# The sample tokens' S5 step moved from the end of the even mixer into the second half's jobs

**Profiler page.** One profiled execution on the slowest core, in us unless ns is written; L12 is line 12 of the kernel. 1 busy time (PEld: TensorE's weight loads), 2 busy tenths in 40 slices (PEclk: granted clock), 3 DMA queues, 4 the chain that ended last, 5 costly groups with the idle time before them and its releaser, 6 DMA issues.

```text
span 1863.8 us, 32433 instructions; the slowest of 8 cores (1845.7 to 1863.8 us)
## 1 busy us (share of the span) xinstructions
PE 1591.0 (85%) x9891; PEld 899.6 (48%) x9967; DVE 1101.7 (59%) x2142; ACT 955.2 (51%) x2168; POOL 66.6 (4%) x169
## 2 busy tenths in 40 slices
PE   2778667989999896889999588999989876999995
PEld 1545345434444342334444455566656433666664
DVE  7766571486532635776632578665265468876445
ACT  5636224765533425765532476565443377766433
POOL 2000000000100000000100000000000000001000
PEclk9998866999999998999999798999999988999998
DMA  9211113315770095225760621649106722246202
GB/s 165 40 20 24 32 46 106 68 35 104 114 131 1 6 202 116 46 37 93 124 121 1 218 49 23 112 92 169 27 1 143 177 77 52 42 88 128 51 6 92
DMA packets 44190, 148.21 MB, mean 80 GB/s; under 512 B 12305, under 2 KB 12521, under 8 KB 35607
## 3 DMA queue, kind: packets, MB, share of 16 engines
q0 software_dynamic: 16160, 93.89, 28.5%
q1 hardware_dynamic: 27863, 52.24, 10.2%
HBM read 223.47 MB, written 18.07 MB: 130 GB/s over the span
## 4 chain that ended last, share of the span: by engine, by line
PE 61%; DVE 19%; DMA 7%; issue 7%; ACT 5%; SPq 1%; DVEq 1%; ACTq 0%; POOLq 0%
PE bank L950 16%; PE bank L927 13%; PE bank L932 13%; DVE arena L743 4%; DMA arena<-w_gu 3%; PE bank L874 3%; DVE arena L745 3%; DMA arena<-gsd 2%; PE bank L1182 2%; PE bank L1597 2%; PE bank L1581 1%; DVE arena L796 1%; DVE arena L763 1%; DMA gsd<-arena 1%; PE bank L699 1%
## 5 line engine op out<-in xcount | busy, mean ns | idle before, releaser
L927 PE MATMUL bank<-arena 128*128 128x512 bf16 (+2 forms) x1747 | 347.2, 340 | 17.8 <-DMA arena<-w_gu 9.2
L932 PE MATMUL bank<-arena 128*128 128x512 bf16 (+2 forms) x1745 | 348.4, 342 | 12.0 <-DVE arena L1018 11.0
L950 PE MATMUL bank<-arena 128*128 128x344 bf16 (+2 forms) x1748 | 318.1, 337 | 0.6
L796 DVE SCALAR_TENSOR_TENSOR arena<-arena,bank 128x512 f32<-128x512 f32 (+2 forms) x160 | 93.0, 582 | 266.0 <-PE bank L950 217.3
L927 PEld LDWEIGHTS bank<-arena 128*128 128x128 bf16 x1760 | 172.8, 99 | 158.1 <-issue 24.1
L932 PEld LDWEIGHTS bank<-arena 128*128 128x128 bf16 x1760 | 173.7, 99 | 151.4 <-issue 17.9
L1027 DVE SCALAR_TENSOR_TENSOR arena<-arena 128x512 f32<-128x512 f32 (+2 forms) x220 | 141.7, 644 | 163.3 <-ACT arena L994 163.1
L950 PEld LDWEIGHTS bank<-arena 128*128 128x128 bf16 x1760 | 172.2, 98 | 134.4
L989 ACT COPY arena<-bank 128x512 f32<-128x512 f32 (+2 forms) x220 | 110.0, 500 | 220.8 <-PE bank L927 220.8
L711 ACT CAST arena<-arena 128x512 bf16<-128x512 f32 (+2 forms) x160 | 84.7, 529 | 238.9 <-DVE arena L796 223.3
L874 PE MATMUL bank<-arena 128*128 128x512 bf16 (+2 forms) x636 | 136.4, 357 | 30.3 <-ACT arena L1206 23.4
(11 more groups left out here) (255 smaller groups left out, 1795.8 us busy)
## 6 DMA issues: line engine op xcount, KB each, us to landing
arena<-w_gu POOLq DMA_DIRECT2D x44, 1024.0 KB, 9.8
arena<-w_dn POOLq DMA_DIRECT2D x32, 704.0 KB, 17.2
arena<-gsd SPq DMA_DIRECT2D x48, 263.0 KB, 7.3
arena<-xp SPq DMA_DIRECT2D x16, 512.0 KB, 13.3
arena<-w_inc POOLq DMA_DIRECT2D x8, 1024.0 KB, 14.3
yp<-arena SPq DMA_DIRECT2D x16, 512.0 KB, 3.5
gsd<-arena SPq DMA_DIRECT2D x16, 263.5 KB, 7.0
arena<-gsd SPq DMA_DIRECT2D x16, 262.8 KB, 8.7
```

The costliest lines, as they stand in the source:

```text
L796: dve.scalar_tensor_tensor(x, x, ALPHA, bank((tag, m))[:, :n], ALU.mult, ALU.add).then_inc(*S.res(tag, m))
L927: ins = pe.matmul(gb[:, :n], sv[:, k, j * 128:(j + 1) * 128], XB[:, k, c0:c0 + n], start=k == 0, stop=k == 7)
L932: ins = pe.matmul(ub[:, :n], sv[:, k, 256 + j * 128:256 + (j + 1) * 128], XB[:, k, c0:c0 + n], start=k == 0, stop=k == 7)
L950: ins = pe.matmul(bk, WDN[:, m, k * 128:(k + 1) * 128], HID[:, k, c0:c0 + n], start=k == 0, stop=k == NH - 1)
```

**Starting point.**

| what | value |
|---|---|
| time, median of 3 runs | 1869.12 us |
| profiled execution: its time, its span on the slowest core | 1865.32 us, 1863.8 us |
| spans of the eight cores | 1845.7 to 1863.8 us |
| busy share: TensorE, VectorE, ScalarE | 85%, 59%, 51% |
| 260 to 280 us (jobs 4 to 7): TensorE, VectorE, ScalarE busy; granted clock | 13.44, 16.50, 12.75 of 20 us; 0.50 |
| 280 to 300 us: the same; share of the DMA engines | 11.46, 2.18, 4.36 of 20 us; 0.50; 0.78 |
| 300 to 310 us: the same without DMA | 10.00, 6.42, 6.67 of 10 us; 0.84 |
| 310 to 325 us: the same | 12.12, 0.43, 7.59 of 15 us; 0.55 |
| 325 to 335 us: the same | 9.95, 0.33, 8.41 of 10 us; 1.00 |

**Computes.**

```python
def _s5(u, s0, ...):
    bu = jnp.einsum('gpc,btgc->btgp', b_bar, ug)
    if s0 is not None:                      # sample tokens
        bu = bu.at[:, 0].add(lam_bar[None] * s0)
    ...
    _, s = lax.associative_scan(_scan_combine, (a, bu), axis=1)
    y = jnp.real(jnp.einsum('gcp,btgp->btgc', c_mat, s)).reshape(bn, t, D_A) + d_skip * uf
    g = jax.nn.gelu(y)
    out = g * jax.nn.sigmoid(g @ glu_w + glu_b)
    return out, s[:, t - 1]                 # the new states are outputs
```

**Modification.** The states of the sample tokens are loaded as rows (token and block of groups) on all 128 partitions, three transfers in place of eight, and earlier. TensorE turns them by eight transposes of 128 x 128 ahead of job 6's products; the step's products stand between jobs 4 and 5, the turn of the results and of the new states after job 5's outputs, and only the sample tokens' small GLU is left after the jobs, ahead of the second half's GLU. A product with a shift matrix puts the inputs on the partitions that let `BM` serve in place of a copied part of it. VectorE's part comes after job 4 and after job 5's next modulation. Four of the eight x rows are sent once job 7's input products are done, into buffers of their own; the other four after the last job. The wait for the stores of the new states moves from the projection to ScalarE's GLU.

```diff
-    S0T = [view(BMS_W, [NS, 16, 128]), view(CM2_W, [NS, 16, 128])]
-    S0W = [view(BM_W, [NS, 16, 128]), view(X32_W, [NS, 16, 128])]
-    SNT = view(STG_W, [NS, 32, 128])
-    BM7 = view(U_W, [16, 32, 128], BF16)
-    K_ = Region(X32_W + 2048)
-    US = K_.take([16, 512], BF16)
-    S0B = K_.take([128, 512], BF16)
+    S0 = view(XST_W + 256, [128, 4, 192])
+    TQ = [view(XST_W + 512, [128, 4, 128]), view(SIG_W, [128, 4, 128])]
+    SNT = view(SIG_W, [128, 4, 128])
+    S0B = view(SIG_W + 512, [128, 4, 128], BF16)
+    US = view(SIG_W + 768, [16, 512], BF16)
+    USP = VNT[:, 8, :]
+    Y32S = VT
+    K_ = Region(XST_W + 256)
     G32S = K_.take([128, 4, NS])
     GABS = K_.take([128, 4, NS], BF16)
     SIGS = K_.take([128, 4, NS])
-    assert K_.w <= U_W
-    K_ = Region(UT_W)
-    TQ = [K_.take([128, 32, NS]) for _ in range(2)]
-    SNS = K_.take([128, 32, NS])
-    Y32S = K_.take([NS, 512])
-    assert K_.w <= SIG_W
+    assert K_.w <= XST_W + 512
+    SHIFT = view(E_.w, [16, 128], BF16)
+    assert E_.w + 64 <= ARENA_WORDS
...
+    XROWS0 = [view(w, [128, 1024]) for w in (BM_W, BM_W + 1024, BMS_W, BMS_W + 1024)] + XROWS[0:4]
...
+        sre = D["sare"].rearrange("s (q g n) -> (s q) g n", q=8, g=4)
+        sim = D["saim"].rearrange("s (q g n) -> (s q) g n", q=8, g=4)
+        sp.wait_ge(*S.xt[1, 8, 0])
+        sp.dma_start(out=S0[:, :, 0:64], in_=sre).then_inc(*S.s0_in.dma(0))
+        sp.dma_start(out=S0[:, :, 64:128], in_=sim).then_inc(*S.s0_in.dma(1))
+        sp.dma_start(out=S0[:, :, 128:192], in_=sre).then_inc(*S.s0_in.dma(2))
         sp.wait_ge(*S.vn[1, 8])
         sp.dma_start(out=D["sbv"][:, :], in_=VN).then_inc(*S.sbv_out.dma(0))
         sp.wait_ge(*S.yb[1, 1, 3])
         sp.dma_start(out=YMD[:, 4:8, 0:1024], in_=YB1).then_inc(*S.ym_out.dma(0))
         sp.wait_ge(*S.yb[1, 2, 3])
         sp.dma_start(out=YMD[:, 4:8, 1024:NCOL], in_=YBS).then_inc(*S.ym_out.dma(1))
+        sp.wait_ge(*S.xss[0])
+        sp.wait_ge(*S.xj[1, 7])
+        sp_load_x(sp, 0, 0, 4)
+        sp.wait_ge(*S.snt[0])
+        sp.dma_start(out=D["sars"].rearrange("s (q g n) -> (s q) g n", q=8, g=4), in_=SNT[:, :, 0:64]
+                     ).then_inc(*S.sn_out.dma(0))
+        sp.dma_start(out=D["sais"].rearrange("s (q g n) -> (s q) g n", q=8, g=4), in_=SNT[:, :, 64:128]
+                     ).then_inc(*S.sn_out.dma(1))
+        sp.wait_ge(*S.fs[1])
         sp.wait_ge(*S.yj[1, 7])
-        sp.dma_start(out=BM7, in_=BM[112:128, :, :]).then_inc(*S.bm7_in.dma(0))
-        sp.wait_ge(*S.fs[1])
-        sre = D["sare"].rearrange("s (g n) -> s g n", g=32)
-        sim = D["saim"].rearrange("s (g n) -> s g n", g=32)
-        sp.wait_ge(*S.bm7_in[0])
-        for h in range(2):
-            g = slice(16 * h, 16 * h + 16)
-            sp.dma_start(out=S0T[h][:, :, 0:64], in_=sre[:, g, :]).then_inc(*S.s0_in.dma(h, 0))
-            sp.dma_start(out=S0T[h][:, :, 64:128], in_=sim[:, g, :]).then_inc(*S.s0_in.dma(h, 1))
-            sp.dma_start(out=S0W[h][:, :, 0:64], in_=sim[:, g, :]).then_inc(*S.s0_in.dma(h, 2))
-            sp.dma_start(out=S0W[h][:, :, 64:128], in_=sre[:, g, :]).then_inc(*S.s0_in.dma(h, 3))
-        sp_load_x(sp, 0)
+        sp_load_x(sp, 0, 4, 8)
...
+        pe_sample_states(pe)
         pe_yt(pe, 1, 0)
         pe_xj(pe, 1, 6)
         pe_yj(pe, 1, 4)
+        pe_sample_block(pe)
         pe_yt(pe, 1, 1)
         pe_xj(pe, 1, 7)
         pe_yj(pe, 1, 5)
+        pe_sample_turn(pe)
         pe_yt(pe, 1, 2)
         pe_yj(pe, 1, 6)
...
-    def pe_sample(pe):
+    def pe_sample_states(pe):
+
+        pe.wait_ge(*S.gtok[0])
         bk = take_e(pe, ("us",), "us", (0,))
         for g in range(32):
             ins = pe.matmul(bk[:16, g * NS:(g + 1) * NS], AS[:, g * 16:(g + 1) * 16], identb[:NS, :NS], start=True,
                             stop=True)
         ins.then_inc(*S.usm(0))
-        for w, tiles in ((0, S0T), (1, S0W)):
-            bk = take_bank_at(pe, w, ("s0", w), "sns", (0,))
-            for h in range(2):
-                pe.wait_ge(*S.s0_in[1, 3])
-                for gi in range(16):
-                    g = 16 * h + gi
-                    ins = pe.transpose(bk[:, g * NS:(g + 1) * NS], tiles[h][:, gi, :], ident[:NS, :NS])
+        pe.wait_ge(*S.s0_in[2])
+        for w in range(2):
+            bk = take_e(pe, ("s0", w), "tq", (w,))
+            for gi in range(4):
+                ins = pe.transpose(bk[:, gi * 128:(gi + 1) * 128], S0[:, gi, 64 * w:64 * w + 128], ident)
             ins.then_inc(*S.s0t(w))
-    def pe_sample_out(pe):
+    def pe_sample_block(pe):
+
         pe.wait_ge(*S.us[0])
-        pe.wait_ge(*S.bm7_in[0])
-        bk = take_bank_at(pe, 2, ("xss",), "sns", (0,))
-        for g in range(32):
-            ins = pe.matmul(bk[:, g * NS:(g + 1) * NS], BM7[:, g, :], US[:, g * NS:(g + 1) * NS], start=True, stop=True)
-        ins.then_inc(*S.xss(0))
+        bk = take_e(pe, ("usp",), "usp", (0,))
+        pe.matmul(bk, SHIFT, US, start=True, stop=True).then_inc(*S.uspm(0))
         pe.wait_ge(*S.s0b[0])
-        bk = take_bank_at(pe, 3, ("yss",), "ye_s", (0,))
+        bk = take_e(pe, ("yss",), "ye_s", (0,))
         for g in range(32):
             yo = bk[:NS, g * 16:(g + 1) * 16]
             pe.matmul(yo, US[:, g * NS:(g + 1) * NS], TOEP[0:16, g, 0:16], start=True, stop=False)
-            ins = pe.matmul(yo, S0B[:, g * NS:(g + 1) * NS], CM1[:, g, 0:16], start=False, stop=True)
+            ins = pe.matmul(yo, S0B[:, g % 4, :].rearrange("p (s q) -> p s q", q=8)[:, :, g // 4], CM1[:, g, 0:16],
+                            start=False, stop=True)
         ins.then_inc(*S.yss(0))
+        pe.wait_ge(*S.usp[0])
+        bk = take_e(pe, ("xss",), "sns", (0,))
+        for g in range(32):
+            ins = pe.matmul(bk[:, g * NS:(g + 1) * NS], BM[:, g, :], USP[:, g * NS:(g + 1) * NS], start=True, stop=True)
+        ins.then_inc(*S.xss(0))
+
+    def pe_sample_turn(pe):
+        pe.wait_ge(*S.ye_s[0])
         bk = take_e(pe, ("yts",), "gl_s", (0,))
-        pe.wait_ge(*S.ye_s[0])
         for m in range(4):
             ins = pe.transpose(bk[:, m * NS:(m + 1) * NS], Y32S[:, m * 128:(m + 1) * 128], ident[:NS, :NS])
         ins.then_inc(*S.yts(0))
-        bk = take_e(pe, ("zs",), "sg_s", (0,))
+        pe.wait_ge(*S.sns[0])
+        bk = take_e(pe, ("snt",), "snt", (0,))
+        for gi in range(4):
+            ins = pe.transpose(bk[:, gi * 128:(gi + 1) * 128], TQ[0][:, gi, :], ident)
+        ins.then_inc(*S.sntm(0))
+
+    def pe_sample_glu(pe):
         glv = GLW.rearrange("p (k n) -> p k n", k=4)
         pe.wait_ge(*S.gbf_s[0])
+        bk = take_e(pe, ("zs",), "sg_s", (0,))
         for m in range(4):
             for k in range(4):
                 ins = pe.matmul(bk[:, m * NS:(m + 1) * NS], glv[:, k, m * 128:(m + 1) * 128], GABS[:, k, :],
                                 start=k == 0, stop=k == 3)
         ins.then_inc(*S.zms(0))
-        pe.wait_ge(*S.sns[0])
-        for q in range(8):
-            bk = take_e(pe, ("snt", q), "snt", (q,))
-            for gi in range(4):
-                ins = pe.transpose(bk[:NS, gi * 128:(gi + 1) * 128], SNS[:, 4 * q + gi, :], ident)
-            ins.then_inc(*S.sntm(q))
     def pe_even(pe):
         pe.wait_ge(*S.identb[0])
...
         pe_setup(pe)
         pe_half0(pe)
         pe_half1(pe)
-        pe_sample(pe)
+        pe_sample_glu(pe)
+        pe_glu(pe, 1)
         pe.wait_ge(*S.fs[1])
         bk = take_e(pe, ("fst",), "fst", (0,))
         pe.transpose(bk[:32, 0:128], ZINIT, ident).then_inc(*S.fst_tr(0))
-        pe_glu(pe, 1)
-        pe_sample_out(pe)
...
-        act_gl(act, 1, 0)
-        act_ye(act, 1, 4)
-        act_gl(act, 1, 1)
-        act_ye(act, 1, 5)
-        act_gl(act, 1, 2)
-        act_ye(act, 1, 6)
-        act_ye(act, 1, 7)
-        act_gl(act, 1, 3)
-
-    def act_sample(act):
         act.wait_ge(*S.usm[0])
         act.copy(US, bank(("us",))[:16, :]).then_inc(*S.us(0))
         act.wait_ge(*S.s0t[0])
-        act.copy(S0B, bank(("s0", 0))).then_inc(*S.s0b(0))
-
-    def act_sample_out(act):
+        act.copy(S0B, r4(bank(("s0", 0)))).then_inc(*S.s0b(0))
+        act_gl(act, 1, 0)
+        act_ye(act, 1, 4)
+        act.wait_ge(*S.uspm[0])
+        act.copy(USP, bank(("usp",))).then_inc(*S.usp(0))
         act.wait_ge(*S.yss[0])
         act.copy(Y32S, bank(("yss",))[:NS, :]).then_inc(*S.ye_s(0))
+        act_gl(act, 1, 1)
+        act_ye(act, 1, 5)
         act.wait_ge(*S.yts[0])
         act.activation(G32S, bank(("yts",))[:, 0:4 * NS].rearrange("p (a b) -> p a b", a=4), AF.Gelu_apprx_tanh
                        ).then_inc(*S.gl_s(0))
         act.wait_ge(*S.gl_s[0])
         act.copy(GABS, G32S).then_inc(*S.gbf_s(0))
-        act.wait_ge(*S.zms[0])
-        for m in range(4):
-            ins = act.activation(SIGS[:, m, :], bank(("zs",))[:, m * NS:(m + 1) * NS], AF.Sigmoid,
-                                 bias=colP(PC["glub"] + m))
-        ins.then_inc(*S.sg_s(0))
-        act.wait_ge(*S.s0t[1])
```

(78 more changed lines are left out.)

**Estimate beforehand.** The prediction took a chain through the even mixer's tail, not any engine's load, to bound the core: 1869 - 31.5 + 11 + 4 = 1852.5 us. It forecast 1853 us, 8 times in 10 between 1842 and 1862 us.

**Outcome.** Run time went down by 0.79%.

The changed kernel takes 1853.18 us (median of 4 runs, 1852.50 to 1856.22) against 1868.74 us for the kernel before in the same comparison: a ratio of 0.9921, 95% interval 0.9908 to 0.9933. The profiled execution took 1856.22 us, with spans of 1831.2 to 1854.7 us; the median core of the two dies went from 1853.2 and 1855.6 us to 1838.8 and 1841.6 us.

The account below looks back on a forecast made before the run.

Parts of the forecast that it names:

- 14.2 us ahead of the second half's GLU: Mixer's tail, after the last job: loading sample states and 64 small transposes delay the GLU; removing this saves 14.2 us.
- 17.3 us behind it: Behind the second half's GLU: sample block, its turn, small GLU and 32 transposes delay x transposes; removing them saves 17.3 us.
- 11 us among the jobs: Given back: sample work ahead of job 7's input products delays modulation 10 us; the last addition brings it to 11 us.
- 4 us in the tail: Given back: last sigmoid, sample gate and x copies' wait keep about 3.5 us after the GLU, the small GLU 0.6 us.
- The sample step was put at 268 us: TensorE's queue: the sample block starts near 268 us, once VectorE's sample products after job 4 free its banks.
- Job 7's modulation, put at 279 us: VectorE: job 7's input products end near 279 us, so its modulation starts 10 us late, against 269.16 us before.
- The prediction's rival: Bank waits put sample work between jobs in full series, 25 us instead of 11; late x rows add 7: 1873 us; no separate chance.

**Why the prediction was right.**

**The total.** 1853 us was forecast and 1853.18 us measured. The chain through the mixer's tail that the prediction followed is the one that got shorter. Its sum took two stretches out of the mixer's tail, 14.2 us ahead of the second half's GLU (states loaded and turned) and 17.3 us behind it (the sample step, its small GLU and the turn of the new states), and gave back 11 us among the jobs and 4 us in the tail. The traces show 17.1 us gained at the start of the output projection (331.99 to 314.89 us) where the sum said 16.5 us.

**Two terms were off and cancelled.** That the total fits so closely is luck. The jobs' last product on VectorE starts 14.1 us late (291.02 instead of 276.90 us), not 11. The sample step was put at 268 us in TensorE's queue and stands at 270.73 us, since VectorE first waits 2.07 us for job 6's input products and then needs 1.02 us for the first of two sample products, which in the kernel before took 0.69 us; only behind it, at 269.29 us, do job 4's output products start in TensorE's queue, and behind these the step. Job 7's modulation, put at 279 us, starts at 282.69 us. In the other direction, the 4 us kept in the tail did not appear: the small GLU fits into TensorE's wait for the last GELU cast, and behind the GLU the x transposes start after 0.11 us and take the same 6.99 us as before; only the GLU is 0.6 us longer (9.54 instead of 8.95 us). ScalarE's copies of the turned rows, from 309.92 us on, follow closely enough not to hold TensorE up. The jobs' last product in the kernel before:

```profile
276.90 0.68 DVE L2298 TENSOR_TENSOR arena<-arena 128x512 bf16<-128x512 f32 x1
```

**The main cause is another part of the change than the sum credited.** The sum booked the gain to moving work off the tail and under the jobs. The main cause is that the sample work itself became shorter: with the states as rows on 128 partitions, the way from their load to the x transposes takes 26.4 us instead of 45.7 us, though nothing of it is moved under the jobs. Given that layout, the runs show that the move is worth nothing measurable. With the step put back behind the jobs the kernel took 1852.3 us (ratio to the kernel before 0.9927, interval 0.9911 to 0.9944); with the states' load and turn put back there as well it took 1850.81 us (0.9924, 0.9904 to 0.9944), against 0.9921 (0.9908 to 0.9933) for the whole change; with the x rows sent only after the last job, 1853.49 us (0.9919, 0.9900 to 0.9937). The x transposes tell the same: by the median of the eight cores they start at 323.1 us before, at 306.2 us after the change, at 306.6 us with the step put back and at 303.4 us with the load and turn put back as well. What stays in the version with everything late is the states as rows on all 128 partitions, with the shift product that replaces a copy of a part of `BM`, and the step ahead of the GLU instead of behind it. The 26.4 us of its chain run from 278.06 to 304.50 us, the 45.7 us of the kernel before from 279.24 to 324.95 us, each on its slowest core. Lines of the kernel before that the division rests on, from its chain:

```profile
279.24 3.03 DMA arena<-arena
282.35 0.35 SPq L1508
...
307.61 0.89 PE bank L1777 x32
...
316.93 1.28 ACT L1997
```

The 19.3 us divide so; 0.5 us of it are gaps between the parts:

| part of the tail | before, us | as rows, all late, us |
|---|---|---|
| states' transfers, from the first issue (before, with the copy of `BM`) | 11.9 (279.24 to 291.14) | 4.8 (278.06 to 282.86) |
| turn of the states | 6.98, 64 small transposes | 1.94, 8 full ones |
| the step's products | 7.9 (307.61 to 315.55) | 9.1 (284.80 to 293.86, with the shift) |
| outputs to the end of the small GLU, less the turn of the new states | 3.95 (315.55 to 319.50) | 1.46 (293.86 to 296.41, less 1.09) |
| turn of the new states | 5.45, 32 transposes | 1.09, 4 transposes |
| the second half's GLU | 8.95 | 7.99 |

The transfers and both turns are 16.5 us of the 19.3 (7.1 + 5.0 + 4.4). Of the transfers' 7.1 us, 3.1 us (279.24 to 282.35) are the copy of `BM` and the wait for it, which the shift product spares and not the rows; so 13.4 us are the layout's own. No run shows how much of the last transfer's 5.33 us in the kernel before is owed to the x rows, which are sent right behind it from 286.17 us on. The line of the small GLU, 2.5 us, is an effect of the order: 1.28 us of it is a table load (at 316.93 us) that the sample tokens' GELU needed behind the GLU, whose sigmoids had gone before, and that does not occur ahead of it; and ScalarE's copy of the step's outputs now runs beside TensorE's products for the new states. Layout and order were not run one without the other, so this division rests on the trace; that neither the early load, nor the place between the jobs, nor the early x rows is needed is shown by runs.

**Why the move gains nothing.** It trades one wait for another. The step's products are in series with the end in both places: behind the jobs they stand in the chain, and with 62 of the 64 left out among the jobs the kernel took 1846.61 us and the GLU started 6.3 us earlier. Among the jobs they stand in TensorE's queue ahead of job 7's input products, the outputs of jobs 5 to 7 and the turns of jobs 2 to 7, and after them ScalarE still has three rounds of GELU and cast to do. Taking away VectorE's 8.43 us wait for job 7's input products, by putting these ahead of the step (and VectorE's last addition for the new states behind job 6), gave 1849.29 us and a GLU only 3.1 us earlier: VectorE finished 6.5 us earlier, and then ScalarE set the end. The prediction's rival, bank waits in full series for 25 us and late x rows for 7 us, did not occur: 13.5 us were lost among the jobs, and no row was late. Whether the move would have gained with the states still on 16 partitions was not run.

**What stays open.** By the median of the eight cores the x transposes start 16.9 us earlier (323.1 to 306.2 us), but the median spans of the two dies are only 14.4 and 14.0 us shorter. The 2 to 3 us between are lost behind the mixer and were not traced to a cause; nor was it traced why the 2.8 us that the x transposes start earlier with everything put back do not show in the ratio.

The Trainium skill's page "DMA: Bandwidth & Descriptors" (Rules for kernel authors) advises to join many small transfers into one large one and calls transfers under 64 KB mostly overhead. The trace agrees in direction: eight transfers of 64 KB to 16 partitions held the tail for 8.8 us (282.35 to 291.14), three of 128 KB to 128 partitions for 4.8 us.

**What to carry to other kernels.**

Before moving work out of a tail into another stage, ask whether its cost there is in series too: here TensorE's queue, then ScalarE's, feeds the stage's next step in order and charged 6.3 to 7.0 of the 7.4 us of the work that was left out. Shortening the work itself, by spreading 16 partitions of data over 128 so that 64 transposes become 8, and 8 transfers 3, paid among the jobs and behind them. A total that comes out right does not show which part of a change earned it; put the parts back one at a time.

**What the runs showed of the hardware that was not expected.**

A product with few columns of weights is not cheap in TensorE's queue. In the kernel before, each of the step's 64 products, with 16 columns of weights and 16 moving ones, took 0.11 us from start to start at a granted clock of 0.50 (310.0 to 315.5 us), as much as the jobs' products with 128 columns of weights and 128 moving ones (0.11 us at 0.50). The moving columns are not the reason: in the changed kernel the 32 products right behind the step (line 1791), with 128 columns of weights and 16 moving ones, took 0.95 us together, 0.03 us each, at 0.50 (278.8 to 279.8 us). Why the narrow weights cost more the rows do not show. Weights read at a stride made it worse: in the changed kernel the weight load of line 1785, 16 columns taken eight elements apart, lasts 107 ns at 0.50, where line 1784 of the kernel before loads the same number of contiguous columns in 88 ns. First the lines after, then the line before (durations ns min/median/max, first and last start us; weights as partitions*columns, then the moving operand):

```profile
L1785 PEld LDWEIGHTS bank<-arena x32: 106/107/107, 271.3 to 278.6; 128*16 128x16 bf16 x32
```

```profile
L1791 PE MATMUL bank<-arena x32: 174/174/193, 278.8 to 279.6; 128*128 128x16 bf16 x32
```

```profile
L1784 PEld LDWEIGHTS bank<-arena x32: 85/88/88, 308.5 to 315.3; 128*16 128x16 bf16 x32
```

The pair of products goes from 0.22 us to 0.24 us by it, in the chain. The Trainium skill's page "TensorE: Matmul & The Clock Gate" (LDWEIGHTS) gives a load time by columns, P / 1.2 ns, from which the estimate for 16 columns is 13 ns; both rows of 16 columns differ from it, and here the measurement decides.

VectorE's products over states grouped eight apart also take longer, 1.02 us for 128x512, where the kernel before took 0.69 us for the same products on contiguous ones:

```profile
298.29 0.69 DVE L2385 TENSOR_TENSOR arena<-bank,arena 128x512 f32<-128x512 f32 x1 [17.41 <-PE bank L1769]
```
